# Expert rows and the second LayerNorm with a token's columns in two halves on 128 partitions

## The chip, the cores and the metric

The kernel runs on the 8 cores of one Trainium2 chip, in two dies of four cores. Each core computes 64 of the 512 tokens and no core waits for another. The metric is the device time of the slowest core, in microseconds (us). Engines are called TensorE (PE; PEld is its weight load), VectorE (DVE), ScalarE (ACT), GpSimd (POOL) and SyncE (SP).

## The reference, cut to what matters

One decoder layer: causal differential attention and a convolution module, an output projection, a first LayerNorm, then a layer that picks 16 experts in each of 8 heads for every token, sums their rows, and a second LayerNorm.

```
mix = einsum('bse,ed->bsd', concatenate([attn, conv]), w_out)
x = layer_norm(ALPHA * x + mix, ln1_g, ln1_b)
# PEER: 8 heads x 16 experts (indices e, gates g) for every token
act = gelu(einsum('td,thkd->thk', x, u_table[e]))
ffn = einsum('thk,thkd->td', g * act, v_table[e])
x = layer_norm(ALPHA * x + ffn, ln2_g, ln2_b)      # mean and variance over 2048 columns
```

## The kernel before, in words

All arithmetic is float32. The first 300 us are the projections, attention and the convolution, fed by weight loads of 1 MB; then come the query product of the experts (`own_unit`, line 808, products W) and, from about 365 us on, the expert stage. A core has 64 tokens and 8 heads with 16 experts each. Four heads stand on partitions 0 to 63 and four on 64 to 127, so that one "expert row" j (of 64, `SLOTS`) is 128 partitions: 64 tokens of two heads at once.

For each j, GpSimd gathers one row of `peer_u` and one of `peer_v` to every partition (1 MB each, `gather`, line 466; 4 buffers for u, 10 for v). VectorE multiplies the u row with the token's x1 and sums (`dot`, line 1330), ScalarE takes the gelu (line 750), and VectorE makes `spread` (`spread_weight`, line 1339): a 128 x 64 matrix that holds the expert's weight at the place of its token. TensorE then adds the expert row to the sum (`add_rows`, line 1027): four products of 512 columns, spread (128 x 64, the stationary operand) times the v row, to PSUM partitions 0 to 63 of the four banks `ACC`. A float32 product is two instructions in the trace, so an expert row is 8 MATMUL of 128x512. The products of `own_unit` (line 808) are of the same size, but go two and two to partitions 0 to 63 and 64 to 127 of one bank.

What sets the order: GpSimd issues the gathers alternately (u of a later j, then v), each u gather after the dot four rows before; TensorE waits for `spread` and for the v row. Ahead of row 62 TensorE runs a filler of 10 products with ones (`keep_clock`, line 930, 20 MATMUL of 128x128), which is of no use to the result. The last three rows are called row 61, the filler, row 62 and row 63 below.

After row 63: `bn_stats` on VectorE (line 1433) bank by bank on 64 partitions, `bn_aggr`, the square root on ScalarE (line 643), the reciprocal and the shift on VectorE, and then the columns in four pieces of 512. VectorE does three pieces in two steps each (lines 1227 and 1230: minus mean times gamma, times 1/std plus beta); ScalarE scales the fourth (line 646), and GpSimd multiplies by gamma and adds beta (lines 457, 459). SyncE stores each piece (line 427, 128 KB each).

Of the kernel before, what the change touches and what calls it, by code (L numbers as in the profile page):

```python
# [54 lines left out]
LN_DVE = 3  # L55

# [124 lines left out]
def layer(nc, x_tailT, x_restT, x_loads, x_own, par, lam_rows, weights, rel_bias_t,  # L181
# [32 lines left out]
    x_tail, X_TAIL = place("x_tail", [P, KT, TAIL], F32)[:2]  # L214
# [64 lines left out]
    qs2, e_ = place("qs2", [P, 2, CB], F32, LOW_END)[0::2]  # L279
    top_v, e_ = place("top_v", [P, 2, TOPK], F32, e_)[0::2]  # L280
# [14 lines left out]
    gb2, e_ = place("gb2", [OWN, 2, D], F32, HI)[0::2]  # L295
# [11 lines left out]
    with ctx:  # L307
# [47 lines left out]
        alpha_ok, sum_ok, y_out = sem("alpha_ok"), sem("sum_ok"), sem("y_out")  # L355

# [6 lines left out]
        def wait_normed(eng, which, c):  # L363

            if c < LN_DVE:
                eng.wait_ge(ln_y, which * LN_DVE + c + 1)
            else:
                eng.wait_ge(ln_yp, which + 1)
# [14 lines left out]
        def _(sp):  # L383
# [41 lines left out]
            for c in range(4):  # L425
                wait_normed(sp, 1, c)
                sp.dma_start(out[:, c * CB:(c + 1) * CB], x1[0:OWN, c * CB:(c + 1) * CB]).then_inc(y_out, 16)
            sp.wait_ge(y_out, 4 * 16)

        @block.gpsimd  # L430
        def _(pool):
# [54 lines left out]
            gamma_beta(0, gb1, gb1_in)  # L486
# [15 lines left out]
            gamma_beta(1, gb2, gb2_in)  # L502

        @block.scalar
        def _(act):
# [135 lines left out]
            def centre(which):  # L641
                act.wait_ge(ln_mvs, which + 1)
                nc.scalar.activation(ln_rstd[:, :], ln_mv[:, 1:2], ACT.Sqrt, bias=EPS).then_inc(ln_std, 1)
                act.wait_ge(ln_r, 2 * which + 2)
                a = x1[0:OWN, LN_DVE * CB:D]
                nc.scalar.activation(a, a if which == 0 else psum[0:OWN, ACC[LN_DVE], :], ACT.Identity, scale=ln_rstd[:, :], bias=ln_shift[:, :]).then_inc(ln_z, 1)  # L646
# [6 lines left out]
            def x1_copy():  # L653
                for c in range(4):
                    wait_normed(act, 0, c)
# [75 lines left out]
            then("W", 5, centre, 0)  # L731
# [24 lines left out]
            centre(1)  # L756

        @block.tensor
        def _(pe):
# [172 lines left out]
            def x1_transposes(c):  # L932
                wait_normed(pe, 0, c)
# [93 lines left out]
            def add_rows(j):  # L1027
                pe.wait_ge(spread_ok, j + 1)
                pe.wait_ge(v_in[j % len(v_slots)], 16 * (j // len(v_slots) + 1))
                for c in range(4):  # L1030
# [485 lines left out]
```

## Time and profile before

| | us |
|---|---|
| median of 3 runs | 762.91 (761.21 to 766.28) |
| the profiled execution's own time | 762.24 |
| its span on the slowest core (core 1) | 760.4 |
| spans of the cores 0 to 7 | 750.3, 760.4, 749.4, 758.7, 750.9, 759.0, 759.6, 750.4 |
| TensorE busy, core 1 | 581.9 (77%) |
| VectorE busy, core 1 | 375.2 (49%) |
| moved by DMA | 225.43 MB, mean 296 GB/s |

The span is the time from the first to the last instruction of a core; the profiled execution's own time has 1.84 us around the span of core 1. Busy shares are means over stages with different limits; PE is counted busy from a matmul's start to its modelled end. The granted clock of TensorE is a share of 2.4 GHz, so 0.50 is 1.2 GHz.

### The profile page before, as it was taken

How to read it: one execution, taken by the hardware profiler on the slowest of the kernel's cores; microseconds unless marked ns; L12 is line 12 of the kernel's file. 1: busy time of each engine (PE TensorE's matmuls, PEld its weight loads, DVE VectorE, ACT ScalarE, POOL GpSimd, SP SyncE). 2: the span in 40 equal slices, each digit the busy share in tenths (PEclk: the TensorE clock that was granted, in tenths of full speed). 3: DMA queues.
4: the chain of work that ended last, by engine and by line, in shares of the span. 5: the costliest groups of instructions: out<-in, count | busy, mean ns of one | idle time of the engine just before them, and what ended most of it. 6: DMA issues, size and time to landing. Idle time of an engine off the chain costs nothing.

```text
span 760.4 us, 5923 instructions; the slowest of 8 cores (749.4 to 760.4 us)
## 1 busy us (share of the span) xinstructions
PE 581.9 (77%) x2170; PEld 286.8 (38%) x2170; DVE 375.2 (49%) x672; ACT 142.7 (19%) x252; POOL 151.2 (20%) x152
## 2 busy tenths in 40 slices
PE   7999993899889999854499666766766665666664
PEld 6777661578467864411132111111211111111112
DVE  4768845995520003453346674754444444444444
ACT  4565613124632111300101010010000000000001
POOL 1002000011000000143323243253322222222301
PEclk9999996999989999986889999898899899999998
DMA  8999977545699399999999999999999999999991
GB/s 250 334 339 308 285 261 228 160 141 104 187 321 346 131 302 337 338 348 346 290 343 341 346 345 339 321 346 342 347 322 335 343 342 341 337 326 343 345 362 34
DMA packets 33293, 225.43 MB, mean 296 GB/s; under 512 B 3880, under 2 KB 4648, under 8 KB 6960
## 3 DMA queue, kind: packets, MB, share of 16 engines
q0 software_dynamic: 18432, 134.23, 51.5%
q1 hardware_dynamic: 12928, 85.46, 34.4%
q10 hardware_dynamic: 1904, 5.36, 3.4%
q8 instruction: 17, 0.28, 0.1%
q14 instruction: 12, 0.10, 0.0%
HBM read 224.49 MB, written 0.54 MB: 296 GB/s over the span
## 4 chain that ended last, share of the span: by engine, by line
DMA 49%; PE 29%; DVE 13%; issue 6%; ACT 1%; POOL 1%; SPq 0%; DVEq 0%; ACTq 0%; POOLq 0%
DMA raw<-peer_u,idx 41%; PE psum L834 6%; PE psum L772 6%; PE psum L808 4%; DMA raw<-weights 3%; DMA raw<-peer_v,idx 3%; PE psum L785 3%; DVE raw_low L1052 3%; PE psum L798 2%; PE psum L852 2%; DVE conv_pr L1122 2%; DVE conv_y L1132 2%; PE psum L1031 2%; DMA raw<-x_loads 1%; PE psum L930 1%
## 5 line engine op out<-in xcount | busy, mean ns | idle before, releaser
L1031 PE MATMUL psum<-raw,spread 128*64 128x512 f32 x512 | 262.1, 664 | 114.7 <-DMA raw<-peer_v,idx 93.4
L1330 DVE SCALAR_TENSOR_TENSOR junk<-raw,x 128x2048 f32<-128x2048 f32 x64 | 146.7, 2292 | 195.3 <-DMA raw<-peer_u,idx 195.3
L1031 PEld LDWEIGHTS psum<-raw,spread 128*64 128x64 f32 x512 | 72.9, 151 | 303.2 <-issue 175.3
L466 POOL DMA_INDIRECT raw<-peer_u,idx x64 | 60.1, 939 | 263.6 <-DVE junk L1330 235.4
L1052 DVE TENSOR_TENSOR raw_low<-raw,hi 128x1024 fp32r<-128x1024 f32 x56 | 68.1, 1252 | 59.0 <-ACT hi L516 58.7
L750 ACT ACTIVATE gelu<-dots 128x1 f32<-128x1 f32 x64 | 12.5, 202 | 352.8 <-DVE junk L1330 352.8
L466 POOL DMA_INDIRECT raw<-peer_v,idx x64 | 70.5, 1102 | 18.3 <-issue 16.4
L516 ACT ACTIVATE hi<-raw 128x1024 fp32r<-128x1024 f32 x56 | 57.0, 1053 | 53.4 <-DMA raw<-weights 35.3
L450 POOL TENSOR_TENSOR bias_t<-bias_t,pars 128x512 f32<-128x512 f32 x8 | 11.9, 1485 | 177.1 <-DMA bias_t<-bias_rows 177.1
L772 PE MATMUL psum<-actT,hi 128*128 128x512 f32 x128 | 41.2, 404 | 6.2 <-issue 3.8
L785 PE MATMUL psum<-actT,hi 128*128 128x512 f32 x128 | 41.6, 406 | 0.0
L798 PE MATMUL psum<-hi,actT 128*94 128x512 f32 x128 | 39.7, 392 | 0.2 <-DVE raw_low L1052 0.2
L457 POOL TENSOR_TENSOR x<-x,gb 64x512 f32<-64x512 f32 x2 | 3.2, 1591 | 145.5 <-ACT x L646 145.5
L808 PE MATMUL psum<-raw,mixT 128*64 128x512 f32 x128 | 29.2, 598 | 0.7 <-ACT mixT L619 0.7
L808 PE MATMUL psum<-raw,x1T 128*64 128x512 f32 x128 | 29.6, 610 | 0.0
L772 PEld LDWEIGHTS psum<-actT,hi 128*128 128x128 f32 x128 | 24.4, 194 | 12.3 <-issue 4.0
L1339 DVE TENSOR_SCALAR spread<-pair_sum,gelu,gate 128x64 f32<-128x64 f32 x64 | 20.2, 322 | 16.5 <-ACT gelu L750 16.5
L834 PE MATMUL psum<-pT_hi,hi 128*128 128x512 f32 x64 | 26.3, 410 | 1.0 <-DVE pT_lo L1192 1.0
L785 PEld LDWEIGHTS psum<-actT,hi 128*128 128x128 f32 x128 | 23.7, 188 | 7.3 <-issue 1.9
L1132 DVE TENSOR_TENSOR conv_y<-conv_pr,conv_y 128x256 f32<-128x256 f32 x60 | 25.8, 431 | 0.1
L1122 DVE TENSOR_TENSOR conv_pr<-conv_in,pars 128x256 f32<-128x256 f32 x62 | 25.8, 418 | 0.1
L834 PE MATMUL psum<-pT_lo,hi 128*128 128x512 f32 x64 | 25.7, 402 | 0.0
(164 smaller groups left out, 549.2 us busy)
## 6 DMA issues: line engine op xcount, KB each, us to landing
raw<-weights SPq DMA_DIRECT2D x71, 1024.0 KB, 14.4
raw<-x_loads SPq DMA_DIRECT2D x4, 1024.0 KB, 14.7
x_rest<-x_restT SPq DMA_DIRECT2D x3, 832.0 KB, 16.4
bias_t<-bias_rows ACTq DMA_DIRECT2D x16, 128.0 KB, 4.6
raw<-weights SPq DMA_DIRECT2D x2, 512.0 KB, 8.7
gb<-gb_first ACTq DMA_DIRECT2D x1, 1024.0 KB, 14.8
keysT<-keys_t ACTq DMA_DIRECT2D x1, 1024.0 KB, 11.3
raw<-peer_u,idx POOLq DMA_INDIRECT x64, 22.0
```

What stands on the lines that cost most here:

```text
L466: nc.gpsimd.indirect_dma_start(row_buffer(slots[s]), None, table[0], bass.IndirectOffsetOnAxis(idx[:, j:j + 1], 0)).then_inc(arrived[s], 16)
L516: nc.scalar.activation(hi[:, n % HI_SLOTS, :, :], unit_raw(u), ACT.Copy).then_inc(unit_hi, 1)
L772: last = nc.tensor.matmul(psum[:, K_BANKS[c], :], w[wi][:, kk, c * P:(c + 1) * P], actT[:, kt, ai, :], start=(kt == 0 and n == 0), stop=(k ...
L785: last = nc.tensor.matmul(psum[:, K_BANKS[2 * pair + c], :], w[wi][:, kk, c * P:(c + 1) * P], actT[:, kt, ai, :], start=(kt == 0 and n == ...
L798: last = nc.tensor.matmul(psum[0:CONV_T, GLU_BANKS[b], :], actT[:, kt, ai, T - CONV_T:T], w[wi][:, kk, :], start=(kt == 0 and n == 0), sto ...
L808: last = nc.tensor.matmul(psum[kk * OWN:(kk + 1) * OWN, bank, :], lhs(kt0 + kk), w[:, kk, :], start=first, stop=end)
L834: last = nc.tensor.matmul(psum[:, bank, :], wide[wi], (pT_hi, pT_lo)[ai][:, kk, :], start=(kk == 0 and m == 0), stop=(kk == LK - 1 and m = ...
L1031: last = nc.tensor.matmul(psum[0:OWN, ACC[c], :], spread[:, j % SPREADS, :], row_buffer(v_slots[j % len(v_slots)])[:, c * CB:(c + 1) * CB] ...
L1052: nc.vector.tensor_tensor(unit_low(u), unit_raw(u), hi[:, wide_before(u) % HI_SLOTS, :, :].bitcast(F32), ALU.subtract).then_inc(unit_lo, 1)
L1122: conv(nc.vector.tensor_tensor(products(tap), conv_in[:, half, tap:tap + OWN], of_channel(tap), ALU.mult))
L1132: conv(nc.vector.tensor_tensor(conv_y[:, half, :], products(tap), conv_y[:, half, :] if tap else of_channel(TAPS), ALU.add))
L1330: nc.vector.scalar_tensor_tensor(junk[:, j % 2, :], row_buffer(u_slots[s]), 1.0, x1[:, :], ALU.mult, ALU.mult, accum_out=dots[:, j:j + 1]) ...
```

## The change

The sum keeps columns 0 to 1023 of a token on partition t and columns 1024 to 2047 on partition 64 + t, in two banks in place of four. An expert row is still four products with the same operands; the two that go to one bank now go to its lower and its upper 64 partitions, and stand one behind the other. The second LayerNorm then works on 128 partitions and 1024 columns: two `bn_stats`, one `bn_aggr` for each half, and a product of TensorE with `half_sum` (0.5 times `pair_sum`, made once on VectorE at the start of the expert stage) that gives to both partitions of a token the mean of the two halves' means and variances. The variance still lacks the squared distance of the half's mean from the whole's, which two small VectorE operations add. The columns come in three pieces: 512 and 256 on VectorE, 256 on ScalarE and GpSimd. gamma and beta lie in halves as well (`gb2`, the same bytes on 128 partitions). The stores are six, three issued by SyncE for the lower half and three by ScalarE for the upper one.

```diff
+HALF = D // 2
+LAST_CUTS = (0, CB, CB + CB // 2, HALF)
-    gb2, e_ = place("gb2", [OWN, 2, D], F32, HI)[0::2]
+    gb2, e_ = place("gb2", [P, 2, HALF], F32, HI)[0::2]
+        def store_half(eng, h):
+            for n in range(3):
+                if n < 2:
+                    eng.wait_ge(y_cols, n + 1)
+                else:
+                    eng.wait_ge(y_pool, 1)
+                a, b = LAST_CUTS[n], LAST_CUTS[n + 1]
+                eng.dma_start(out[:, h * HALF + a:h * HALF + b], y[h * OWN:(h + 1) * OWN, a:b]).then_inc(y_out, 16)
...
+            def last_columns():
+                pool.wait_ge(gb2_in, 16)
+                pool.wait_ge(y_z, 1)
+                cols = slice(LAST_CUTS[2], HALF)
+                nc.gpsimd.tensor_tensor(y[:, cols], y[:, cols], gb2[:, 0, cols], ALU.mult).then_inc(y_zg, 1)
+                pool.wait_ge(y_zg, 1)
+                nc.gpsimd.tensor_tensor(y[:, cols], y[:, cols], gb2[:, 1, cols], ALU.add).then_inc(y_pool, 1)
...
+            def last_norm():
+                act.wait_ge(y_var, 1)
+                nc.scalar.activation(y_own[2][:, :], y_own[1][:, :], ACT.Sqrt, bias=EPS).then_inc(y_std, 1)
+                act.wait_ge(y_shift, 1)
+                act.wait_ge(gelu_ok, SLOTS)
+                cols = slice(LAST_CUTS[2], HALF)
+                nc.scalar.activation(y[:, cols], psum[:, ACC[1], LAST_CUTS[2] - CB:HALF - CB], ACT.Identity,
+                                     scale=y_own[2][:, :], bias=y_own[3][:, :]).then_inc(y_z, 1)
...
             def add_rows(j):
-                for c in range(4):
-                    last = nc.tensor.matmul(psum[0:OWN, ACC[c], :], spread[:, j % SPREADS, :],
-                                            row_buffer(v_slots[j % len(v_slots)])[:, c * CB:(c + 1) * CB],
-                                            start=False, stop=j == SLOTS - 1)
+                for b in range(2):
+                    for h in range(2):
+                        last = nc.tensor.matmul(psum[h * OWN:(h + 1) * OWN, ACC[b], :], spread[:, j % SPREADS, :],
+                                                row_buffer(v_slots[j % len(v_slots)])[:, (2 * h + b) * CB:(2 * h + b + 1) * CB],
+                                                start=False, stop=j == SLOTS - 1)
                     if j == SLOTS - 1:
                         last.then_inc(sum_ok, 1)
...
+            def join_halves():
+                pe.wait_ge(half_ok, 1)
+                pe.wait_ge(y_moments, 1)
+                for h in range(2):
+                    last = nc.tensor.matmul(psum[h * OWN:(h + 1) * OWN, SC_BANKS[0], 0:2], half_sum, y_mv[:, :], start=True, stop=True)
+                last.then_inc(y_halves, 1)
...
+                    nc.vector.tensor_scalar(half_sum, pair_sum[:, :], 0.5, None, ALU.mult).then_inc(half_ok, 1)
...
+            nc.vector.bn_aggr(y_mv[:, :], y_stats[:, :, :].rearrange("p a s -> p (a s)")).then_inc(y_moments, 1)
+            dve.wait_ge(y_halves, 1)
+            mean, var = psum[:, SC_BANKS[0], 0:1], psum[:, SC_BANKS[0], 1:2]
+            last(nc.vector.tensor_tensor(y_own[0][:, :], y_mv[:, 0:1], mean, ALU.subtract))
+            last.wait()
+            nc.vector.scalar_tensor_tensor(y_own[1][:, :], y_own[0][:, :], y_own[0][:, :], var, ALU.mult, ALU.add).then_inc(y_var, 1)
+            last(nc.vector.tensor_copy(y_mv[:, 0:1], mean))
+            dve.wait_ge(y_std, 1)
+            last(nc.vector.reciprocal(y_own[2][:, :], y_own[2][:, :]))
```

The first place is TensorE's queue at its end, where `raw_105`, `raw_106` and `raw_107` are the v rows 61, 62 and 63. Before:

```order
L1031 MATMUL psum<-raw_105,spread 64x512 [waits v_in1,spread_ok]
L1031 MATMUL psum<-raw_105,spread 64x512 x3
L930 MATMUL psum<-ones 128x128 x10
L1031 MATMUL psum<-raw_106,spread 64x512 [waits v_in2,spread_ok]
L1031 MATMUL psum<-raw_106,spread 64x512 x3
L1031 MATMUL psum<-raw_107,spread 64x512 [waits v_in3,spread_ok]
L1031 MATMUL psum<-raw_107,spread 64x512 x3
```

Of the change, in the same place:

```order
L969 MATMUL psum<-ones 128x128 x10
L1071 MATMUL psum<-raw_106,spread 64x512 [waits v_in2,spread_ok]
L1071 MATMUL psum<-raw_106,spread 64x512 x3
L1071 MATMUL psum<-raw_107,spread 64x512 [waits v_in3,spread_ok]
L1071 MATMUL psum<-raw_107,spread 64x512 x3
L1084 MATMUL psum<-y_mv,jmat 64x2 [waits y_moments,half_ok]
L1084 MATMUL psum<-y_mv,jmat 64x2
```

Number and order of the products are the same, the filler too; behind row 63 stand the two products that join the halves (`jmat` is the place of `half_sum`). The second place is VectorE's queue behind its last `spread`. Before:

```order
L1433 BN_STATS ln_stats<-psum 64x6 [waits sum_ok] x4
L1218 BN_AGGR ln_mv<-ln_stats 64x2 [waits ln_stat]
L1220 RECIPROCAL ln_rstd<-ln_rstd 64x1 [waits ln_std]
L1222 SCALAR_TENSOR_TENSOR ln_shift<-ln_mv,ln_rstd 64x1 [waits ln_r]
L1227 SCALAR_TENSOR_TENSOR x_125<-psum,ln_mv,gb_152 64x512 [waits gb2_in]
L1230 SCALAR_TENSOR_TENSOR x_125<-x_125,ln_rstd,gb_152 64x512 [waits ln_c]
L1227 SCALAR_TENSOR_TENSOR x_125<-psum,ln_mv,gb_152 64x512
```

Of the change, from there to the end of its queue (`x_125` is where the output is built):

```order
L1481 BN_STATS y_stats<-psum 128x6 [waits sum_ok] x2
L1483 BN_AGGR y_mv<-y_stats 128x2 [waits y_stat]
L1487 TENSOR_TENSOR y_own_140<-y_mv,psum 128x1 [waits y_halves,y_moments]
L1489 SCALAR_TENSOR_TENSOR y_own_141<-y_own_140,psum 128x1 [waits y_step]
L1490 COPY y_mv<-psum 128x1
L1492 RECIPROCAL y_own_142<-y_own_142 128x1 [waits y_std]
L1494 SCALAR_TENSOR_TENSOR y_own_143<-y_mv,y_own_142 128x1 [waits y_step]
L1500 SCALAR_TENSOR_TENSOR x_125<-psum,y_mv,gb_158 128x512 [waits gb2_in]
L1503 SCALAR_TENSOR_TENSOR x_125<-x_125,y_own_142,gb_158 128x512 [waits y_step]
L1500 SCALAR_TENSOR_TENSOR x_125<-psum,y_mv,gb_158 128x256 [waits y_z]
L1503 SCALAR_TENSOR_TENSOR x_125<-x_125,y_own_142,gb_158 128x256 [waits y_step]
```

Two statistics in place of four; three small operations and a wait for TensorE (`y_halves`) between the statistics and the reciprocal; four column steps in place of six, of which the second two are half as wide.

## Rows read from the trace of the kernel before

**Rows 1.** Spans of the cores, core 6: span, mean granted clock of TensorE.
```profile
core 6: 759.6 us, clock 0.918
```
**Rows 2.** Core 1 by stretches: busy time of each engine, granted clock, DMA share, GB/s.
```profile
380.00:740.00 360.00, 253.15 (x494) 70.34 (x493) 176.92 (x298) 19.90 (x66) 110.58 (x111) 0.91 0.99 340
740.00:750.00 10.00, 10.00 (x39) 4.55 (x37) 2.47 (x6) 1.69 (x3) 0.00 (x0) 1.00 0.15 63
```
**Rows 3.** Groups by line and form, core 1: busy us, mean ns of one.
```profile
L1031 PE MATMUL psum<-raw,spread 128*64 128x512 f32 x512 | 262.1, 664 | 114.7 <-DMA raw<-peer_v,idx 93.4 <-DVE spread L1339 21.4
L808 PE MATMUL psum<-raw,mixT 128*64 128x512 f32 x128 | 29.2, 598 | 0.7 <-ACT mixT L619 0.7
```
**Rows 4.** Timeline of core 1 at the end: start us, length us, what.
```profile
736.02 5.28 PE L1031 MATMUL psum<-raw,spread 128*64 128x512 f32 x8 [2.12 <-DMA raw<-peer_v,idx]
...
743.65 7.08 PE L1031 MATMUL psum<-raw,spread 128*64 128x512 f32 x16
...
750.77 0.69 DVE L1433 BATCH_NORM_STATS2 ln_stats<-psum 64x6 f32<-64x512 f32 x1 [0.17 <-PE psum L1031]
```
**Rows 5.** Timeline of core 1, weight loads of the query product (line 808).
```profile
352.62 0.24 PEld L808 LDWEIGHTS psum<-raw,x1T 128*64 128x64 f32 x2 [0.61 <-issue]
353.47 0.24 PEld L808 LDWEIGHTS psum<-raw,x1T 128*64 128x64 f32 x2 [0.61 <-issue]
...
354.42 0.14 PEld L808 LDWEIGHTS psum<-raw,x1T 128*64 128x64 f32 x2 [0.28 <-issue]
354.85 0.14 PEld L808 LDWEIGHTS psum<-raw,x1T 128*64 128x64 f32 x2 [0.29 <-issue]
```
**Rows 6.** Timeline of core 6, TensorE at the end.
```profile
736.86 3.62 PE L1031 MATMUL psum<-raw,spread 128*64 128x512 f32 x8 [0.34 <-DMA raw<-peer_v,idx]
740.41 2.50 PE L930 MATMUL psum<-ones 128*128 128x128 f32 x20
742.84 7.08 PE L1031 MATMUL psum<-raw,spread 128*64 128x512 f32 x16
```
**Rows 7.** Core 1 by stretches of 1 us: the granted clock stands before the DMA share.
```profile
736.00:737.00 1.00, 0.98 (x2) 0.38 (x3) 0.00 (x0) 0.00 (x0) 0.00 (x0) 0.50 0.97 410
...
739.00:740.00 1.00, 1.00 (x3) 0.28 (x2) 1.00 (x1) 0.00 (x0) 0.00 (x0) 0.82 0.99 418
```
**Rows 8.** Core 6 by stretches of 1 us: DMA share and GB/s stand last.
```profile
743.00:744.00 1.00, 1.00 (x3) 0.30 (x3) 0.00 (x0) 0.24 (x2) 0.00 (x0) 1.00 0.18 57
744.00:745.00 1.00, 1.00 (x3) 0.27 (x2) 0.00 (x0) 0.00 (x0) 0.00 (x0) 1.00 0.02 8
```
**Rows 9.** Timeline of core 1, the second LayerNorm.
```profile
751.50 0.25 DVE L1218 BATCH_NORM_AGGREGATE ln_mv<-ln_stats 64x2 f32<-64x24 f32 x1
...
752.21 0.15 DVE L1222 SCALAR_TENSOR_TENSOR ln_shift<-ln_mv,ln_rstd 64x1 f32<-64x1 f32 x1
...
753.06 0.74 DVE L1230 SCALAR_TENSOR_TENSOR x<-x,ln_rstd,gb 64x512 f32<-64x512 f32 x1
753.32 1.60 POOL L457 TENSOR_TENSOR x<-x,gb 64x512 f32<-64x512 f32 x1 [32.39 <-ACT x L646]
...
756.17 0.97 DVE L1230 SCALAR_TENSOR_TENSOR x<-x,ln_rstd,gb 64x512 f32<-64x512 f32 x1
```
**Rows 10.** The stores of core 1 (line 427): issue ns, first and last start, landing.
```profile
L427 SPq DMA_DIRECT2D out<-x x4: 467/486/580, 753.8 to 757.7; - x4
...
DMA to landing us min/median/max: 2.2/2.2/2.3
```
**Rows 11.** Timeline of core 1, nearest rows for the small operations.
```profile
350.85 1.13 PE L952 MATMUL psum<-keysT,qpT 128*64 128x128 f32 x8 [18.15 <-DVE qpT L1265]
...
361.88 0.66 PE L952 MATMUL psum<-keysT,qpT 128*64 128x128 f32 x8 [1.55 <-DVE qpT L1265]
...
438.70 0.75 DVE L1303 TENSOR_TENSOR cand<-cand,top_f 128x256 f32<-128x256 f32 x2
...
450.69 0.16 DVE L1321 RECIPROCAL gsum<-gsum 128x1 f32<-128x1 f32 x1
```

More of the change, by code:

```diff
@@ L279, in layer @@
     qs2, e_ = place("qs2", [P, 2, CB], F32, LOW_END)[0::2]
+    y_stats, y_end = place("y_stats", [P, 2, 6], F32, MOMENTS)[0::2]
+    y_mv, y_end = place("y_mv", [P, 2], F32, y_end)[0::2]
+    y_own = [place(f"y_own{n}", [P, 1], F32, y_end + n * 32)[0] for n in range(4)]
+    assert y_end + 4 * 32 <= MOMENTS_END
+    half_sum = jmat[:, 0, :]
+    y = x1[:, 0:HALF]
     top_v, e_ = place("top_v", [P, 2, TOPK], F32, e_)[0::2]
@@ L730, in _ @@
                 then("A", 4 * cb + 3, low_rows, cb)
-            then("W", 5, centre, 0)
+            then("W", 5, centre)
             for c in range(4):
@@ L1037, in add_rows @@
                     last.then_inc(v_used, 1)
+            def join_halves():
[4 more added lines that the diff above has]
+                last.then_inc(y_halves, 1)
             pe.wait_ge(qs2_ok, 4)
-            for c in range(4):
-                nc.tensor.matmul(psum[0:OWN, ACC[c], :], alpha_id[:, 0:OWN], x1[0:OWN, c * CB:(c + 1) * CB], start=True, stop=False)
+            for b in range(2):
+                for h in range(2):
+                    nc.tensor.matmul(psum[h * OWN:(h + 1) * OWN, ACC[b], :], alpha_id[:, 0:OWN],
+                                     x1[0:OWN, (2 * h + b) * CB:(2 * h + b + 1) * CB], start=True, stop=False)
             for j in range(SLOTS):
@@ L1429, in _ @@
                         gates(g)
-            for c in range(4):
-                dve.wait_ge(sum_ok, c + 1)
-                nc.vector.bn_stats(ln_stats[:, c, :], psum[0:OWN, ACC[c], :]).then_inc(ln_stat, 1)
-            layer_norm(1, gb2, gb2_in)
-            for c in range(LN_DVE):
-                scale_columns(1, gb2, c, psum[0:OWN, ACC[c], :])
+            last = Steps(dve, y_step)
+            for b in range(2):
+                dve.wait_ge(sum_ok, b + 1)
+                nc.vector.bn_stats(y_stats[:, b, :], psum[:, ACC[b], :]).then_inc(y_stat, 1)
+            dve.wait_ge(y_stat, 2)
+            nc.vector.bn_aggr(y_mv[:, :], y_stats[:, :, :].rearrange("p a s -> p (a s)")).then_inc(y_moments, 1)
+            dve.wait_ge(y_moments, 1)
+            dve.wait_ge(y_halves, 1)
[6 more added lines that the diff above has]
+            last(nc.vector.reciprocal(y_own[2][:, :], y_own[2][:, :]))
+            last.wait()
+            nc.vector.scalar_tensor_tensor(y_own[3][:, :], y_mv[:, 0:1], -1.0, y_own[2][:, :], ALU.mult, ALU.mult).then_inc(y_shift, 1)
+            dve.wait_ge(gb2_in, 16)
+            for n in range(2):
+                cols = slice(LAST_CUTS[n], LAST_CUTS[n + 1])
+                if n == 1:
+                    dve.wait_ge(y_z, 1)
+                last(nc.vector.scalar_tensor_tensor(y[:, cols], psum[:, ACC[n], 0:LAST_CUTS[n + 1] - LAST_CUTS[n]], y_mv[:, 0:1], gb2[:, 0, cols],
+                                                    ALU.subtract, ALU.mult))
+                last.wait()
+                nc.vector.scalar_tensor_tensor(y[:, cols], y[:, cols], y_own[2][:, :], gb2[:, 1, cols], ALU.mult, ALU.add).then_inc(y_cols, 1)
 def in_slot_order(rows):
```

86 lines of the change are left out of this document (45 added, 41 removed).

## The prediction

> **What bounds the kernel now.** I read the spans of the cores first: four of them end near 759 us and four near 750, so the time is that of the late four. Core 1 (the slowest, 760.4 us) and core 6 [rows 1] are the two to follow. Then the stretches of core 1 [rows 2]: through the expert stage, 380 to 740 us, the DMA engines are busy for 0.99 of the time at 340 GB/s, TensorE for 253 of 360 us. That stage is bound by the gathers. From 740 to 750 us the picture turns: DMA share 0.15, TensorE busy for all 10 us. So a faster TensorE can be worth something only in the last 20 us, and there the timeline decides. On core 1 row 61 starts at 736.02 when its gather lands, the filler follows, rows 62 and 63 run from 743.65 without a break, and the last bank is ready when the fourth `bn_stats` starts at 750.77 [rows 4]. I call this moment Z. The LayerNorm takes it from there, and 9.63 us later (760.4 - 750.77) the last store has landed.
>
> **Rows of experts in pairs.** A row is 8 MATMUL. In the old form they follow each other: the 16 of rows 62 and 63 take 7.08 us, 0.43 each [rows 4]. The new form is that of line 808, which sends two products of the same size to the two halves of one bank. There 128 MATMUL take 29.2 us of busy time, 0.23 each, against 0.51 for line 1031 over the whole stage [rows 3]. The weight loads show why: they come two at a time, every 0.43 us at the high clock and every 0.85 us at the low one [rows 5]. So I take the new row at four pairs: 1.72 us at the high clock, 3.42 at the low one, and 0.16 to the end of the last product (7.08 for the two old rows, less 16 x 0.4325). The filler is unchanged, 2.43 us at the high clock (743.65 less its start; on core 6, 742.84 - 740.41 [rows 6]).
>
> In the stage this gains nothing. The gathers set the pace, about 6 us per pair of gathers (2.1 MB at 340 GB/s), and GpSimd's order of gathers is tied to the dots and to buffers ten rows deep, not to the last row added. What is late next is the gather.
>
> **The end, core by core.** Core 1: row 61 starts at 736.02 with the clock at 0.50; it comes back to full between 739 and 740 [rows 7], after TensorE had worked since 736.02. Four slow pairs end at 739.44, the filler at 741.9, row 62 at 743.6, row 63 at 745.3, and Z is 745.5.
> Core 6: row 61 starts at 736.86 [rows 6]. The chain alone would give 744.5 (row 61 fast) to 746.3 (row 61 slow). But the last v row is not there earlier than its last packets, and core 6 still moves 8 GB/s between 744 and 745 [rows 8], one packet of 8 KB. I put its landing at 744.5 (an estimate), so Z is 744.5 + 1.72 + 0.16 = 746.4 either way. This core is the later one now: Z moves from 750.77 on the slowest core to 746.4, **-4.4 us**. Bounds: -5.3 if core 1's number holds for all; -2.7 if row 63 on core 6 runs at the low clock (744.5 + 3.42 + 0.16 = 748.1).
>
> **The second LayerNorm.** Statistics: two in place of four, but the last one starts at Z as before and its 0.69 us depends on columns, not partitions (an operation of one column takes 0.15 on 64 partitions and 0.16 on 128 [rows 9, 11]), and `bn_aggr` keeps 0.25 us [rows 9]: no change. Added on the path: the product that joins the halves, four MATMUL with two columns. The nearest row is 8 MATMUL in 0.66 us, and 1.13 at the low clock [rows 11]; I take 0.5 with its two signals, between 0.3 and 1.1. Two small VectorE operations of 0.16 [rows 11] with a wait each, 0.19: 0.38. Together **+0.9**, so the shift comes 2.3 us after Z in place of 1.44 (752.21 - 750.77 [rows 9]). The copy of the mean lies beside the square root on ScalarE. `half_sum`, one small operation, lies in the stage, where VectorE is busy for 177 of 360 us [rows 2].
>
> Removed: before, VectorE needs 4.93 us from the shift to its last column (752.21 to 756.17 + 0.97). Now a piece of 512 ends 1.59 after the shift's start (752.21 to 753.06 + 0.74), and one of 256 follows in two steps of 0.37 (two operations of 128x256 take 0.75 [rows 11]): 2.33, and 0.23 more if GpSimd slows one step as at 756.17 (0.97 against 0.74 [rows 9]): 2.6 us. GpSimd's piece is half as wide: 0.9 us to the end of ScalarE's step (1.1 with 512 columns, 753.32 - 752.21), then two passes of 0.8 (half of 1.60 [rows 9]): 2.6 us too. **-2.3.**
> Stores: before, two issues of about 0.5 us stand back to back after VectorE's last step, the last at 757.7 [rows 10], and the end is 2.7 us later. Now each of two engines has two such issues left: no change. The tail gains 2.3 - 0.9 = **1.4 us**.
>
> One rule speaks against this term. At 753.06 VectorE's second step, which reads two SBUF tensors, takes 0.74 us although GpSimd's pass starts inside it, at 753.32 [rows 9]; only the step at 756.17 is longer, by 0.23. The Trainium skill, SBUF — State Buffer, Who interferes with whom, says that such a VectorE instruction and a GpSimd instruction that reads SBUF exclude each other whole. By that rule the four operations would stand in line: 1.6 us to the end of the full piece, then 0.8, 0.37 and 0.8, which is 3.6 us in place of 2.6 and leaves 0.4 of the tail's gain. I keep the rows' reading, and 0.4 is the tail's lower bound; its upper one is 1.9 (join 0.3, no slow step, 1.4 + 0.2 + 0.23).
>
> **The sum**: 762.24 - 4.4 - 1.4 = 756.4 for an execution like the profiled one. The median of the runs lies 0.67 above that execution, so I forecast 757.1, 0.8% faster. That is less than the 1% or so that a measurement of this kernel tells from no change.
>
> **The rivals.**
> *The clock takes it back.* Between rows TensorE will now stand idle for some 4 us of 6 in place of some 2.4, and already today row 61 on core 1 starts at 0.50 after 2.12 us of idle time [rows 4, 7]. In the stage that costs nothing, since a slow pair-wise row (3.6 us) still fits into 6. At the end it costs what stays low. For: nothing in the trace shows how soon the clock returns after such a stage. Against: row 61 and the filler run without a break, and on core 1 3.4 us of work brought the clock back [rows 7]. If it stays low to the end, core 6 has 736.86 + 3.42 + 4.86 (filler at half speed) + 2 x 3.42 + 0.3 = 752.3, 1.5 later than Z today; the join takes 0.5 more, the tail still gains 0.9. The kernel is slower, by 0.6: 762.8, or 763.5 for the median. It decides from the point where Z passes 751.7; if the clock is back when row 62 starts, Z is 748.7 at the latest.
> The Trainium skill, TensorE: Matmul & The Clock Gate, Why this matters for your kernels, says to avoid idle gaps between bursts of matmuls because the engine falls back to the low clock; by that rule, row 61 starts slow on every core.
> *Only row 63 is slow*, because TensorE waits for the last gather and the clock falls there: Z is 748.1 on core 6, the time 758.8. For: core 6's last packets come late [rows 8]. Against: that wait follows the filler and row 62 closely.
> *The pairs don't run together.* Rows 62 and 63 stay at 3.5 us each, Z stays, only the tail gains: 761.5. Against it stands line 808 with the same form and sizes [rows 3, 5]; for it, that there the two products have different stationary operands.
> *More than forecast*: all late cores end like core 1 (Z 745.5) and the tail gains 1.9: 762.24 - 5.3 - 1.9 + 0.67 = 755.7, and below 755.3 only if the last gathers land earlier as well, since the four cores that end early free bandwidth.
>
> **How the numbers follow.** Chances: forecast, 755.8 to 758.2, 0.50; more than forecast 0.20; only row 63 slow 0.15; pairs not together 0.06; low clock to the end 0.06; a loss in the tail beyond its bound 0.03. The likeliest's time is 757.1. The range leaves out the two cases above 761 and the best of the second, less than 2 in 10: 754.8 to 760.6. Faster by over 1% means below 755.3: 0.16. Slower by over 1% (above 770.5) no case reaches; I leave 0.02. Within 1%: 0.82.
>
> **What would show it.** Weight loads of the expert rows come in pairs and the 16 MATMUL of rows 62 and 63 take 3.6 us where nothing interrupts them. The expert stage keeps its DMA share of 0.99 and its length, with a lower granted clock. Row 63 starts when its gather lands, not when TensorE is free. `bn_stats` to shift takes 2.3 us, shift to the last column 2.6. The forecast is wrong if the filler or rows 62 and 63 run at 0.50, if the join takes over 1 us, or if VectorE's second step stretches by a whole GpSimd pass.

## The result, and the profile after

The changed kernel took 757.04 us (median of 13 runs) against 763.36 (13 runs of the kernel before on the same chip): a ratio of 0.9917, interval 0.9888 to 0.9946, so 0.5 to 1.1% faster. The medians are of all runs; the ratios and intervals, here and below, go by the runs in the faster of the two states that a program on all cores shows. Forecast were 757.1 and a range of 754.8 to 760.6. The profiled execution took 757.31 us, with a span of 755.5 on its slowest core, core 7, and cores 1, 2 and 5 close to it. Two of the spans (span, mean granted clock), which answer to [rows 1]:

```profile
core 5: 754.5 us, clock 0.782
...
core 7: 755.5 us, clock 0.787
```

Core 7 by stretches answers to [rows 2] (busy us of PE, PEld, DVE, ACT and POOL with counts, then granted clock, DMA share, GB/s), and its group of the expert rows to [rows 3] (busy us, mean ns of one, idle time before):

```profile
380.00:735.00 355.00, 197.92 (x486) 47.71 (x483) 172.82 (x292) 19.79 (x65) 109.97 (x110) 0.63 0.99 338
735.00:745.00 10.00, 7.86 (x36) 4.11 (x36) 4.66 (x6) 1.90 (x4) 0.00 (x0) 0.83 0.75 317
```
```profile
L1071 PE MATMUL psum<-raw,spread 128*64 128x512 f32 x512 | 205.9, 949 | 165.8 <-DMA raw<-peer_v,idx 139.3 <-DVE spread L1384 26.5
```

TensorE has 56 us less to do in the rows (205.9 against 262.1), its granted clock in the stage falls from 0.91 to 0.63, and the stage is as long as it was: DMA share 0.99, 338 GB/s. From the first dot on VectorE (at 334 to 335 us, while the query product still runs) to the last it takes 399.9 us (mean of the cores) against 399.3. The gain that this trace shows lies behind it. The timeline of core 7 at the end (start us, length us, what) answers to [rows 4, 9]:

```profile
737.03 2.95 PE L1071 MATMUL psum<-raw,spread 128*64 128x512 f32 x8 [2.45 <-DMA raw<-peer_v,idx]
...
739.91 3.12 PE L969 MATMUL psum<-ones 128*128 128x128 f32 x20
...
742.95 1.94 PE L1071 MATMUL psum<-raw,spread 128*64 128x512 f32 x8
...
743.44 0.14 PEld L1071 LDWEIGHTS psum<-raw,spread 128*64 128x64 f32 x2 [0.29 <-issue]
743.87 0.14 PEld L1071 LDWEIGHTS psum<-raw,spread 128*64 128x64 f32 x2 [0.28 <-issue]
...
745.06 1.94 PE L1071 MATMUL psum<-raw,spread 128*64 128x512 f32 x8 [0.17 <-DMA raw<-peer_v,idx]
...
747.04 0.70 DVE L1481 BATCH_NORM_STATS2 y_stats<-psum 128x6 f32<-128x512 f32 x1 [0.16 <-PE psum L1071]
...
748.12 0.28 PE L1084 MATMUL psum<-y_mv,jmat 128*64 128x2 f32 x4 [1.13 <-DVE y_mv L1483]
...
749.39 0.16 DVE L1494 SCALAR_TENSOR_TENSOR y_own<-y_mv,y_own 128x1 f32<-128x1 f32 x1
...
750.24 0.75 DVE L1503 SCALAR_TENSOR_TENSOR x<-x,y_own,gb 128x512 f32<-128x512 f32 x1
750.30 1.28 POOL L486 TENSOR_TENSOR x<-x,gb 128x256 f32<-128x256 f32 x1 [29.59 <-ACT x L683]
...
751.43 0.48 DVE L1503 SCALAR_TENSOR_TENSOR x<-x,y_own,gb 128x256 f32<-128x256 f32 x1
751.65 0.84 POOL L488 TENSOR_TENSOR x<-x,gb 128x256 f32<-128x256 f32 x1
```

A row of 8 MATMUL takes 1.94 us, with weight loads two at a time every 0.43 us, as line 808 had it in [rows 5]. Z (the start of the last `bn_stats`) is 747.04, the shift starts at 749.39, the last column is ready at 751.65 + 0.84 = 752.49 on GpSimd (VectorE has done its own at 751.91), and the stores have landed at 755.5. From slowest core to slowest core the terms are:

| term | forecast | measured |
|---|---|---|
| Z | -4.4 | 750.77 to 747.04: -3.73 |
| Z to shift | +0.9 | 1.44 to 2.35: +0.91 |
| shift to last column | -2.3 | 4.93 to 3.10: -1.83 |
| last column to end of span | 0 | 3.26 to 3.01: -0.25 |
| around the span | 0 | 1.84 to 1.81: -0.03 |
| sum | -5.8 | 762.24 to 757.31: -4.93 |

One core's Z moves by several us with the moment at which its stage ends, and the term of Z holds that too: the last dot of the slowest core starts at 738.38 before and at 739.41 after, and from there to Z it takes 12.39 us before (the longest of the eight cores) and 7.63 after. So two further figures are used below, each a mean over the eight cores of a profiled execution, read from each core's VectorE timeline: Z less the start of the last dot (line 1375), which leaves the stage's length out, and the end of the span less Z.

### The profile page after: what moved, and what is told of

It reads as the page before. It is cut to its first block, busy times and chain, and to the rows that moved or that the text cites. A ratio compares the mean times of both kernels' runs of the same rounds, so it can differ in the third digit from the quotient of the medians.

```text
span 755.5 us, 5936 instructions; the slowest of 8 cores (746.6 to 755.5 us)
## 1 busy us (share of the span) xinstructions
PE 528.1 (70%) x2174; PEld 265.3 (35%) x2174; DVE 372.1 (49%) x672; ACT 142.9 (19%) x252; POOL 149.7 (20%) x152
## 4 chain that ended last, share of the span: by engine, by line
DMA 50%; PE 26%; DVE 14%; issue 6%; POOL 2%; SPq 1%; ACT 1%; POOLq 0%; DVEq 0%; ACTq 0%
DMA raw<-peer_u,idx 41%; PE psum L873 6%; PE psum L847 5%; PE psum L811 4%; DMA raw<-weights 4%; DMA raw<-peer_v,idx 3%; DVE raw_low L1102 3%; PE psum L824 3%; PE psum L837 2%; DVE conv_y L1182 2%; PE psum L891 2%; DVE conv_pr L1172 2%; POOL raw L495 1%; DMA raw<-x_loads 1%; DVE junk L1375 1%
## 5 line engine op out<-in xcount | busy, mean ns | idle before, releaser
L1071 PE MATMUL psum<-raw,spread 128*64 128x512 f32 x512 | 205.9, 949 | 165.8 <-DMA raw<-peer_v,idx 139.3
L1071 PEld LDWEIGHTS psum<-raw,spread 128*64 128x64 f32 x512 | 50.0, 192 | 321.0 <-DVE spread L1384 175.0
L873 PE MATMUL psum<-pT_hi,raw_low 128*128 128x512 f32 x64 | 25.5, 398 | 0.0
```

What stands on the lines that cost most here:

```text
L873: last = nc.tensor.matmul(psum[:, bank, :], wide[wi], (pT_hi, pT_lo)[ai][:, kk, :], start=(kk == 0 and m == 0), stop=(kk == LK - 1 and m = ...
L1071: last = nc.tensor.matmul(psum[h * OWN:(h + 1) * OWN, ACC[b], :], spread[:, j % SPREADS, :], row_buffer(v_slots[j % len(v_slots)])[:, (2 * ...
```

## The experiments

They ran on three chips (e1 to e4, e5 to e8, e9 to e12), each beside the kernel before; the table's first two rows are the comparison above. It has the median time of each, its ratio to the kernel before on the same chip, and the two means in us.

| kernel | time | ratio (interval) | Z less last dot | end less Z |
|---|---|---|---|---|
| before | 763.36 | 1 | 11.04 | 9.68 |
| after | 757.04 | 0.9917 (0.9888 to 0.9946) | 8.01 | 8.48 |
| e1_again | 766.48 | 0.9911 (0.9879 to 0.9943) | 7.85 | 8.48 |
| e2_unpaired | 767.50 | 0.9921 (0.9894 to 0.9947) | 8.12 to the first of two | 9.07 from there |
| e3_nofill | 766.73 | 0.9932 (0.9906 to 0.9958) | 8.75 | 8.46 |
| e4_psum_mid | 766.49 | 0.9921 (0.9894 to 0.9948) | 8.22 | 8.24 |
| e5_wide | 762.58 | 0.9964 (0.9951 to 0.9977) | 10.90 | 8.47 |
| e6_warm_rows | 761.80 | 0.9949 (0.9929 to 0.9968) | 7.75 | 8.54 |
| e7_one_queue | 761.04 | 0.9949 (0.9935 to 0.9963) | 8.37 | 9.59 |
| e8_tail | 758.96 | 0.9914 (0.9899 to 0.9930) | 8.04 | 8.18 |
| e9_again2 | 759.82 | 0.9916 (0.9902 to 0.9929) | 8.34 | 8.57 |
| e10_pairs_only | 765.04 | 0.9988 (0.9975 to 1.0001) | 9.22 | 11.08 |
| e11_no_last_gather | 759.41 | 0.9911 (0.9885 to 0.9936) | 7.41 | 8.39 |
| e12_tail2 | 760.02 | 0.9925 (0.9899 to 0.9951) | 8.04 | 8.15 |

The changed kernel itself stands in it three times: Z less last dot is 8.01, 7.85 and 8.34 there, so a difference below 0.5 in that column says nothing by itself; end less Z holds within 0.1.

**e1_again and e9_again2: the changed kernel again.**

> The changed kernel as it is, beside the others on the same chip. Theory A (rows 62 and 63 in pairs and a shorter LayerNorm): 757, 5 to 7 us under the kernel before. In the profile the last bn_stats starts 8.3 to 8.6 us ahead of the end of the span, against 9.6 before. Which core is last may differ from one execution to the next.

> The changed kernel itself, unchanged, on the same chip as the three runs beside it. Every theory: about 0.991 to 0.993 of the kernel before; over the eight cores Z minus the last dot product about 7.9 us, end minus Z about 8.5 us.

The ratio comes out as 0.9917, 0.9911 and 0.9916 in three comparisons. By the two means, the rows gain 3.0 us (11.04 to 8.01) and the LayerNorm with its stores 1.2 (9.68 to 8.48), 4.2 together, while the ratios are worth 6.3 to 6.9 us. Over the runs behind the ratios of e1_again and e9_again2 the mean span of the eight cores falls by 4.4 us (759.3 to 754.9) and 4.7 (757.6 to 752.9), about as the two means have it, but that of the slowest core by 6.7 (771.0 to 764.3) and 6.1 (763.9 to 757.9). So 1.3 to 2.3 us of the gain come from a slowest core that ends less far behind the mean; no run here shows why.

**e5_wide: all four products over 128 partitions again, with ones in place of the weights.**

```diff
-                        last = nc.tensor.matmul(psum[h * OWN:(h + 1) * OWN, ACC[b], :], spread[:, j % SPREADS, :],
+                        last = nc.tensor.matmul(psum[:, ACC[b], :], ones[:, :],
...
```

> Each product of an expert row goes to all 128 partitions, so that no two can stand beside each other (128 columns of ones take the place of the weights: the rows are summed without their weights, of the same number of products and columns). Everything else is as in the changed kernel. Theory A (the gain at the end is the pairing): rows 62 and 63 take 7.0 us in place of 3.65, the granted clock of the stage is 0.87 to 0.93, the last bn_stats starts 2.5 to 4 us later, and the ratio to the kernel before is 0.996 to 0.999 in place of 0.991. Rival B (the gain is the LayerNorm on 128 partitions): ratio 0.990 to 0.993.

Core 1, the slowest of this kernel, TensorE at the end:

```profile
736.45 5.37 PE L1071 MATMUL psum<-raw,ones 128*128 128x512 f32 x8 [2.38 <-DMA raw<-peer_v,idx]
741.65 2.39 PE L969 MATMUL psum<-ones 128*128 128x128 f32 x20
743.88 7.03 PE L1071 MATMUL psum<-raw,ones 128*128 128x512 f32 x16
```

With products that take the whole width, the last two rows need 7.03 us again, Z less last dot is back at 10.90, and the rows' part of the gain is gone (0.9964, which is still 2.7 us). The LayerNorm's part stays, at 8.47; the two means account for 1.35 of the 2.7.

**e2_unpaired: lower, lower, upper, upper in place of lower, upper, lower, upper.**

```diff
-                for b in range(2):
-                    for h in range(2):
+                for h in range(2):
+                    for b in range(2):
...
```

> Same layout and same LayerNorm, but the four products of a row go lower half, lower half, upper half, upper half, so only the middle two stand beside each other on different halves. Theory A (the gain at the end is the pairing): rows 62 and 63 take 6.0 to 7.1 us in place of 3.65, the granted clock of the stage rises towards 0.9, the time is 2.3 to 4 us above the changed kernel: 759.3 to 761. Rival B (the gain is the LayerNorm on 128 partitions): within 1 us of the changed kernel.

The pairs were to fall apart, and didn't. Core 7, TensorE and its weight loads at row 62:

```profile
749.69 1.94 PE L1071 MATMUL psum<-raw,spread 128*64 128x512 f32 x8 [0.58 <-DMA raw<-peer_v,idx]
```
```profile
749.66 0.23 PEld L1071 LDWEIGHTS psum<-raw,spread 128*64 128x64 f32 x4 [0.74 <-issue]
750.14 0.18 PEld L1071 LDWEIGHTS psum<-raw,spread 128*64 128x64 f32 x2 [0.25 <-issue]
750.57 0.18 PEld L1071 LDWEIGHTS psum<-raw,spread 128*64 128x64 f32 x2 [0.25 <-issue]
```

Same 1.94 us, same pairs of loads every 0.43: read like this, the lower and the upper products run beside each other in either order of issue. So the run does not separate the pairs from the LayerNorm, as it was meant to; e5_wide does that, and e10_pairs_only in part. What the order changes is when a bank is complete. Here both banks are ready at the end only, both statistics stand behind row 63, and from the last dot to the end it takes 8.12 + 9.07 = 17.2 us against 16.3 of e1_again.

**e10_pairs_only: the kernel before with pairs alone.** The odd products go to the upper partitions of their own four banks; ScalarE copies the two upper pieces down ahead of the old LayerNorm.

```diff
-                    last = nc.tensor.matmul(psum[0:OWN, ACC[c], :], spread[:, j % SPREADS, :],
+                    last = nc.tensor.matmul(psum[c % 2 * OWN:(c % 2 + 1) * OWN, ACC[c], :], spread[:, j % SPREADS, :],
...
+            for c in (1, 3):
+                act.wait_ge(sum_ok, c + 1)
+                nc.scalar.activation(x1[0:OWN, c * CB:(c + 1) * CB], psum[OWN:P, ACC[c], :], ACT.Copy).then_inc(low_y, 1)
```

> The kernel before with one part of the change alone: the odd products of each expert row go to the upper 64 partitions of four banks, so that a row's products stand in pairs, and the two upper pieces are copied by ScalarE to the 64 partitions before the old LayerNorm, which is unchanged. Theory A (the pairs alone shorten the last rows, the LayerNorm's halves are a separate gain): Z minus the last dot product 8.0 to 9.0 us over the eight cores (11.0 before, 8.0 with the change; one copy of about 0.6 us may lie on the path), end minus Z about 9.7 to 10.3 us, ratio 0.994 to 0.998. Rival (the two halves of the LayerNorm are needed for the rows' gain as well): Z minus the last dot product stays near 11 us and the ratio near 1.000.

All three figures miss: 9.22, 11.08 and 0.9988. Core 3, the slowest, from row 63 on:

```profile
751.63 1.94 PE L1035 MATMUL psum<-raw,spread 128*64 128x512 f32 x8 [0.40 <-DMA raw<-peer_v,idx]
752.72 0.69 DVE L1440 BATCH_NORM_STATS2 ln_stats<-psum 64x6 f32<-64x512 f32 x1 [4.12 <-PE psum L1035]
...
754.59 0.67 DVE L1440 BATCH_NORM_STATS2 ln_stats<-x 64x6 f32<-64x512 f32 x1
...
757.16 1.56 POOL L458 TENSOR_TENSOR x<-x,gb 64x512 f32<-64x512 f32 x1 [30.14 <-ACT x L647]
757.52 1.74 DVE L1231 SCALAR_TENSOR_TENSOR x<-x,ln_mv,gb 64x512 f32<-64x512 f32 x1
...
758.80 1.59 POOL L460 TENSOR_TENSOR x<-x,gb 64x512 f32<-64x512 f32 x1
759.30 1.63 DVE L1234 SCALAR_TENSOR_TENSOR x<-x,ln_rstd,gb 64x512 f32<-64x512 f32 x1
760.86 0.73 DVE L1231 SCALAR_TENSOR_TENSOR x<-psum,ln_mv,gb 64x512 f32<-64x512 f32 x1
```

The rows run in 1.94 us, but now four statistics are the longer chain: the first starts 1.09 us after row 63, the last at 2.96, where the changed kernel's last starts 1.98 after it. Of the rows' 3.0 us only 1.8 stay (11.04 to 9.22). And the first step on a copied piece, with two SBUF inputs, takes 1.74 us where the same step from PSUM takes 0.73: it ends at 759.26, half a us behind GpSimd's pass (757.16 + 1.56 = 758.72). The later step of that piece takes 1.63 in the same way. So in this run the old LayerNorm gives back 1.4 us (9.68 to 11.08) of the 1.8, and it does so by the copies to SBUF that the run itself needs; a way down that leaves the pieces in PSUM was not tried.

**e4_psum_mid: VectorE's intermediate in PSUM**, so that its second step reads one SBUF tensor.

```diff
...
+                mid = psum[:, ACC[n], 0:LAST_CUTS[n + 1] - LAST_CUTS[n]]
+                last(nc.vector.scalar_tensor_tensor(mid, mid, y_mv[:, 0:1], gb2[:, 0, cols], ALU.subtract, ALU.mult))
...
```

> The column steps of VectorE leave their intermediate in PSUM, so that the second step reads one SBUF tensor (beta) in place of two. Theory D (GpSimd's passes of 1.28 and 0.84 us contain a wait for VectorE's steps with two SBUF inputs): both GpSimd passes take 0.55 to 0.7 us, VectorE's steps keep 0.74 and 0.48, the last column comes 0.5 to 0.8 us earlier after the shift (2.3 to 2.6 us in place of 3.1), the time is 0.6 us shorter, which the profile shows and the time hardly. Rival E (GpSimd is that slow by itself): its passes stay at 1.28 and 0.84.

Core 7, the slowest, from the shift on:

```profile
759.25 0.16 DVE L1494 SCALAR_TENSOR_TENSOR y_own<-y_mv,y_own 128x1 f32<-128x1 f32 x1
...
760.12 0.75 DVE L1503 SCALAR_TENSOR_TENSOR x<-psum,y_own,gb 128x512 f32<-128x512 f32 x1
760.17 0.72 POOL L486 TENSOR_TENSOR x<-x,gb 128x256 f32<-128x256 f32 x1 [30.09 <-ACT x L683]
...
760.90 2.01 SPq L390 DMA_DIRECT2D out<-x  x3
760.90 2.19 ACTq L390 DMA_DIRECT2D out<-x  x3
760.97 0.72 POOL L488 TENSOR_TENSOR x<-x,gb 128x256 f32<-128x256 f32 x1
```

GpSimd's passes take 0.72 and 0.72 in place of 1.28 and 0.84, and its last column is ready 2.44 us after the shift (761.69 - 759.25), not 3.10. But the last store starts no earlier. A queue's second issue waits for VectorE's second piece (ready at 761.78) and starts at 761.82; the third stands behind it and starts at 762.33 on SyncE and 762.37 on ScalarE, 3.12 us after the shift. In the changed kernel the last store starts at 752.52, 3.13 after it: GpSimd's wait there was hidden behind the two issues ahead. The end gains 0.24 all the same (8.48 to 8.24), all of it between the last issue and the end (2.98 to 2.77, mean of the cores); why is open.

**e7_one_queue: all six stores issued by SyncE**, in the order in which the pieces become ready.

```diff
-            store_half(sp, 0)
+            for n in range(3):
+                for h in range(2):
...
-            store_half(act, 1)
```

> All six stores are issued by SyncE. Theory H (a store costs 0.5 us of its issuer, and the last issues stand in line): four issues are left after VectorE's last step in place of two, the end of the span comes 0.9 to 1.2 us later after the shift (7.0 to 7.3 us in place of 6.1). Rival I (landing decides, the issues are hidden): unchanged within 0.2 us.

Core 4, the slowest, SyncE's queue:

```profile
752.25 3.74 SPq L454 DMA_DIRECT2D out<-x  x6
```

Six issues take 3.74 us on one queue, the end comes 7.2 us after the shift in place of 6.1 (theory H), and end less Z grows by 1.1, to 9.59, nearly what it was before the change: without the second queue the LayerNorm's gain is given back.

**e8_tail and e12_tail2: e4_psum_mid with the stores in two pieces of 512 columns for each half.**

```diff
-            for n in range(3):
-                if n < 2:
-                    eng.wait_ge(y_cols, n + 1)
-                else:
+            for n in range(2):
+                eng.wait_ge(y_cols, n + 1)
+                if n:
                     eng.wait_ge(y_pool, 1)
-                a, b = LAST_CUTS[n], LAST_CUTS[n + 1]
+                a, b = n * CB, (n + 1) * CB
...
```

> The intermediate of VectorE's steps in PSUM as before, and the stores in two pieces of 512 columns for each half in place of three (the second waits for VectorE's and GpSimd's last step). Theories D and H: last column 2.5 us after the shift in place of 3.1, one issue left for each queue in place of two, end of the span 5.3 to 5.6 us after the shift in place of 6.1, time 0.6 to 0.8 us under the changed kernel (ratio 0.989 to 0.992). If the larger store lands later by as much as an issue saves, 5.8 us.

> The changed kernel with VectorE's intermediate tile of the second LayerNorm in PSUM (as in e4_psum_mid) and the stores in two pieces of 512 columns for each half (as in e8_tail). Theory: end minus Z 8.1 to 8.3 us against 8.5 with the change, so 0.2 to 0.4 us less (0.0003 to 0.0005 of the time), which the medians do not tell from the changed kernel's. Rival (fewer, larger stores land earlier as a whole): 1 us or more less.

Both labels are the same kernel on two chips. The last two issues of each queue on core 7 of the changed kernel, and the two on core 5 of e8_tail (out<-in, engine, count, KB each, median us from issue to landing):

```profile
out<-x SPq DMA_DIRECT2D x2, 64.0 KB, 2.1
out<-x ACTq DMA_DIRECT2D x2, 64.0 KB, 2.4
```
```profile
out<-x SPq DMA_DIRECT2D x2, 128.0 KB, 2.4
out<-x ACTq DMA_DIRECT2D x2, 128.0 KB, 2.9
```

End less Z is 8.18 and 8.15: 0.1 below e4_psum_mid. One issue fewer (the last starts 2.57 us after the shift) is set against a larger last store that lands 0.3 to 0.5 later; the end is 5.8 us after the shift, as expected for that case. In time neither is told from the changed kernel (0.9914 and 0.9925 against 0.9911 to 0.9917), so no better version was found.

**e3_nofill: no filler ahead of row 62.**

```diff
-                if j == SLOTS - 3:
-                    keep_clock(10, QP_BANKS[0])
```

> The changed kernel without the filler of ten products between rows 61 and 62 (it has no part in the result). Theory A, that the filler buys the clock for rows 62 and 63: row 62 starts 2.5 to 3.5 us earlier where its gather is there, but rows 62 and 63 run at 0.50 or partly so, the last row then ends 3.4 to 3.7 us after its gather landed and the time is 0.5 to 2 us longer. Rival C, that the filler only stands in the way: rows 62 and 63 start when their gathers land, at the high clock, and the time is 0.5 to 1 us shorter.

Core 6, the slowest:

```profile
750.88 5.22 PE L1071 MATMUL psum<-raw,spread 128*64 128x512 f32 x16 [1.77 <-DMA raw<-peer_v,idx]
```

Rows 62 and 63 start on the low clock and take 5.22 us in place of 3.65; on six of the eight cores they take 5.0 to 6.3. Z less last dot grows by 0.9 against e1_again, on the same chip, and is 0.4 above the highest of the three profiles of the changed kernel. The time (0.9932 against 0.9911) doesn't tell the two apart. So the filler still does something, 0.4 to 0.9 us of that mean.

**e6_warm_rows: the filler behind every row from 8 to 61.**

```diff
-                if j == SLOTS - 3:
+                if 8 <= j <= SLOTS - 3:
```

> The filler of ten products stands behind every expert row from 8 to 61, so that TensorE is busy as long as before. Theory F (the lower clock of the stage is hidden, and on the slowest core the last gather decides): the granted clock of the stage returns to 0.9 to 1.0, row 61 takes 1.94 us on every core, rows 62 and 63 start when their gathers land, and the time stays within 1 us of the changed kernel (ratio 0.989 to 0.993). Rival G (the low clock costs time at the end): row 61 and the filler take 1.7 to 3 us less on every late core and the time falls by as much (ratio 0.987 to 0.989).

Core 3, the slowest, TensorE at the end:

```profile
747.69 1.94 PE L1071 MATMUL psum<-raw,spread 128*64 128x512 f32 x8 [0.41 <-DMA raw<-peer_v,idx]
750.61 1.94 PE L1071 MATMUL psum<-raw,spread 128*64 128x512 f32 x8 [0.97 <-DMA raw<-peer_v,idx]
```

The mean granted clock is back at 0.90 to 0.92 on every core. Here and on three other cores rows 62 and 63 now both wait for their gathers; but row 61 takes 1.94 us on five cores only (2.33 to 3.22 on the others), and on core 2 rows 62 and 63 start slow after a wait of 2.32 us and take 5.25. Z less last dot is 7.75, 0.1 to 0.6 lower, which its scatter covers: where TensorE is fast, the gather decides. By its median the time is not lower but 2 to 3 us higher (0.9949, outside the expected 0.989 to 0.993); its interval overlaps those of the changed kernel. In the trace the stage begins late (first dot at 340.7 us, mean of the cores, against 338.1 in e8_tail) although the added work only comes behind row 8, and it is 1.1 us longer (398.9 against 397.7); why is open.

**e11_no_last_gather: row 63 added from row 62's buffer.**

```diff
-                    gather_v(v)
+                    if v < SLOTS - 1:
+                        gather_v(v)
...
```

> The changed kernel without the gather of the last expert row: row 63 is added from row 62's buffer, so the sum lacks one row and counts another twice. Theory B (at the end TensorE's own chain, a slow row 61, the filler and two rows, decides on most cores): Z minus the last dot product falls by less than 0.5 us from 7.9. Rival (the last gather decides, as on the core that ended last): it falls by 1 us or more, and row 63 starts right behind row 62 on every core.

Core 1, one of its late cores, TensorE at the end:

```profile
736.48 3.68 PE L1073 MATMUL psum<-raw,spread 128*64 128x512 f32 x8 [1.80 <-DMA raw<-peer_v,idx]
740.09 3.63 PE L970 MATMUL psum<-ones 128*128 128x128 f32 x20
743.65 3.65 PE L1073 MATMUL psum<-raw,spread 128*64 128x512 f32 x16
```

The measured fall lies between the two expectations: 7.41 is 0.9 below e9_again2 on the same chip, and 0.4 below the lowest of the three profiled executions (0.5 below the 7.9 that the expectation names). Row 63 runs right behind row 62 on all cores, as the rival had it. But on core 1 the chain of row 61 (low clock), filler (mostly low clock) and two rows leaves no gap at all, and the time, of two runs, is that of the changed kernel (0.9911). At the end two bounds lie within a us of each other: the last gather and TensorE's own chain.

## Why the prediction held, and where it did not

**What bounds the kernel: held.** The gathers set the stage's pace before and after (DMA share 0.99, 399.3 and 399.9 us). A granted clock lower by a third cost nothing in it that these traces show.

**Rows in pairs: held.** 1.94 us for a row; 3.65 to 3.74 for rows 62 and 63 where nothing interrupts them (forecast 3.6). e5_wide lets every product take the whole width, and the 3 us are gone.

**"The filler is unchanged, 2.43 us at the high clock": failed.** This step carried core 1's Z, and the prediction had named a filler at 0.50 as a sign that the forecast is wrong; the time came out as forecast all the same. Core 1 of the changed kernel, TensorE at the end, and by stretches of 1 us (the granted clock stands before the DMA share):

```profile
734.59 3.68 PE L1071 MATMUL psum<-raw,spread 128*64 128x512 f32 x8 [2.07 <-DVE spread L1384]
738.20 3.54 PE L969 MATMUL psum<-ones 128*128 128x128 f32 x20
741.67 3.66 PE L1071 MATMUL psum<-raw,spread 128*64 128x512 f32 x16
```
```profile
739.00:740.00 1.00, 1.00 (x6) 1.00 (x6) 0.73 (x3) 0.24 (x2) 0.00 (x0) 0.50 0.93 393
740.00:741.00 1.00, 1.00 (x9) 1.00 (x8) 0.30 (x1) 1.00 (x1) 0.00 (x0) 0.79 0.66 279
741.00:742.00 1.00, 1.00 (x9) 0.75 (x9) 0.00 (x0) 0.45 (x2) 0.00 (x0) 1.00 0.19 66
```

The clock comes back inside the filler, not ahead of it, so the filler takes 2.9 to 3.5 us on the four late cores. From row 61's start to Z core 1 needs 10.78 us (734.59 to 745.37), where the forecast had 9.48 (736.02 to 745.5). The shorter pairs are done before the clock returns. On core 7, which decided the time, this cost almost nothing: row 63 waited for its gather all the same. By the rule of the Trainium skill, TensorE: Matmul & The Clock Gate, Why this matters for your kernels, row 61 starts slow on every core. Two of the four late cores agree (cores 1 and 5, 3.68 us each, at 0.50). On cores 2 and 7 row 61 starts at the high clock and falls within its first us (3.14 and 2.95 us), and on the slowest core of e1_again and of e9_again2 it runs at the high clock throughout (1.94).

**"Row 63 starts when its gather lands": held on the slowest core, in this execution by little.** On core 7 it waits 0.17 us for it; on the slowest cores of e1_again and e9_again2 it waits 0.50 and 1.48. In the three profiled executions of the changed kernel row 63 waits for its gather on 16 of 24 cores and follows row 62 without a gap on 8, all of which had a slow row 61. By the prediction's own terms core 6's chain alone, with a fast row 61, gives 744.6 and not 744.5, which changes nothing. The landing estimate of 744.5 was 0.56 early (745.06), and from there Z took 1.98 in place of 1.88: together the 0.66 by which the term of -4.4 was mis-sized. That it came so close is partly luck, since the two landings are those of two cores in two executions, whose stages end at different moments.

**Join and small operations: held.** 2.35 us from Z to the shift; forecast 2.3.

**"Two passes of 0.8" and 2.6 us from shift to last column: failed, at 3.10.** I read [rows 9] as VectorE and GpSimd running beside each other, because VectorE's step kept its 0.74 us. It was GpSimd that waited. Its row of 1.60 us holds 0.48 until VectorE's step ends (753.32 to 753.80), and half of it was no price for a pass alone. VectorE was done 2.52 us after the shift, as forecast; GpSimd's second pass ended 0.58 behind it. e4_psum_mid takes VectorE's second SBUF input away and both passes fall to 0.72; e10_pairs_only gives VectorE's first step one and it grows from 0.73 to 1.74. On the slowest core of e9_again2 the order turned round:

```profile
751.63 1.32 DVE L1503 SCALAR_TENSOR_TENSOR x<-x,y_own,gb 128x512 f32<-128x512 f32 x1
751.68 0.72 POOL L486 TENSOR_TENSOR x<-x,gb 128x256 f32<-128x256 f32 x1 [29.85 <-ACT x L683]
```

There GpSimd keeps its 0.72 and VectorE's step takes 1.32 in place of 0.75; its last step ends 3.1 us after the shift and the span 6.6 after it, in place of 2.5 and 6.1. This is the sign that the prediction had named, VectorE's second step stretched by most of a GpSimd pass; it stands on two of the 24 cores of the three profiles. The rule I had set aside (the Trainium skill, SBUF — State Buffer, Who interferes with whom) agrees with these rows. The 3.6 us that I worked out by it were too many, since they used the same inflated 0.8 for a pass. Where GpSimd waits, as on core 7, the loss is 0.5 us at the last column and, at the start of the last store, next to nothing (e4_psum_mid).

**Stores: no change forecast, -0.25 measured, and the -0.25 is no gain.** It only counts from GpSimd's late column, and the last store waits as long for the two issues ahead of it. From the end of VectorE's last step to the end of the span it takes 3.59 us (751.91 to 755.5) where it took 3.26 (757.14 to 760.4). So the path to the end was VectorE's and the stores': the first came out as forecast, the second 0.3 longer. e7_one_queue shows what the second queue is worth: with one, end less Z is 1.1 longer.

**The median.** I added 0.67 to the profiled execution's time, as in the runs before; the median after lies 0.27 below it. The terms came out 0.9 short and this offset 0.9 too high, so that 757.1 meets 757.04 is luck: two errors of opposite sign. That a change of 0.8% could not be told from none was too cautious: the interval of 0.9888 to 0.9946 leaves 1 out.

**The rivals.** The clock does return before row 62 with the filler in place, so it does not take the gain back; without the filler it costs 0.4 to 0.9 of Z less last dot. Row 63 is slow on none of the 16 cores where it runs alone (1.94). The pairs do run together. "More than forecast" needed Z at 745.5 on all late cores; on core 7 the last gather landed only at 745.06, so that Z could not come before 747.0 there, whatever the filler took. Its 1.9 for the tail was too much besides: GpSimd's piece was put at 2.6 us too, so that by the forecast's own terms a shorter step of VectorE gains nothing, and 1.4 + 0.2 = 1.6 was the most.

**Open:** whether and why e6_warm_rows is slower in time; why one core of each neighbouring pair (0 and 1, 2 and 3, 4 and 5, 6 and 7) ends before the other, by 8.1 to 10.1 us in the profile before and 6.6 to 8.9 in the one after, and not always the same one; and whether that is where the slowest core's 1.3 to 2.3 us beyond the two means come from. No run was made on these.

## What to carry to other kernels

Where a transfer bounds a stage, a faster TensorE is worth only what stands behind the last landing; cost that part as a chain at the clock that the new, idler stage leaves behind, the filler included. When two engines overlap, look which of them has grown against its time alone before calling them independent: the row that keeps its length may be the one that holds the other up, and which of the two waits can change from one execution to the next. A change in two parts may not split into two gains: here the pairs alone gave 0.1%, which their interval does not tell from nothing, because the copies that the old LayerNorm then needed took back at the end most of what they saved. And a forecast can meet the time while its steps miss: here two of them did, and on core 7 both were hidden, one behind the last gather and one behind the store queue.

## What was not expected of the hardware

Products to the lower and the upper 64 partitions ran in 1.94 us a row in either order of issue, lower, lower, upper, upper too. A step of VectorE with two SBUF inputs took 1.74 us in place of 0.73 while GpSimd worked, and GpSimd's pass of 256 columns 1.28 in place of 0.72; when GpSimd came first, its pass took 0.72 and VectorE's step of 512 columns 1.32 in place of 0.75. A store issue took some 0.6 us of its queue (6 in 3.74).
